# A four-layer diffusion backbone on eight cores: the last MLP tile and final norm in quarters, the first layer's norm and weight load rearranged

### What is the reference?

```python
for l in range(DEPTH):                       # DEPTH = 4
    h = rmsnorm(x, g_norm1[l]) * (1.0 + m[1]) + m[0]
    qa, ka, va, ..., gates = project(h, w_in[l], b_gate[l])
    ...                                      # three attention mixers, gated merge, output projection
    x = x + m[2] * merge(...)
    h2 = rmsnorm(x, g_norm2[l]) * (1.0 + m[4]) + m[3]
    x = x + m[5] * (square(relu(h2 @ w_ff1[l])) @ w_ff2[l])
y = rmsnorm(x, g_final)
```

### What was edited?

The last tile is computed as two 256-column accumulations, and residual, square, sum, root and outputs follow for each; their squares are not added on GpSimd but summed by a second matmul into the same bank. The sixteen outputs become eight of 512 columns for the first token half and eight pairs for the second, each pair holding two channel blocks of 256 columns, stored together. In the first layer VectorE makes the norms of the first half before the modulation, into a free part of the arena, and the scale and bias alternate between ScalarE and VectorE. The first query weights come in two column halves with a semaphore each. The waits for the two small matrices move to their first users, and the 512 KB load is issued after the first six stores instead of behind the tokens.

```diff
-    out += [("y", c, h) for c, h in HALVES]
+    out += [("y", c, 0) for c in range(8)]
+    out += [("y", c, 1, q) for q in range(2) for c in range(0, 8, 2)]
...
+        def first_norm(k):
+            return arena[:, OOFF + k * 1024:OOFF + (k + 1) * 1024].bitcast(F32)
...
                     b = (dst, l, "A")
-                    if j == 0 and h == 0:
+                    if b == ("q", 0, "A") and j == 0 and h == 0:
+                        pe.wait_ge(s_q0, 16)
+                    elif h == 0 and j == (2 if b == ("q", 0, "A") else 0):
                         wait_weights(pe, b)
...
-                        if h not in halves:
+                        if h not in halves and (l, h, k % 2) == (0, 0, 1):
+                            pe.wait_ge(HTV.sem, HTV.at(k))
+                        elif h not in halves:
                             pe.wait_ge(HTD.sem, HTD.at(l, 0, k, h))
...
+                if l == DEPTH - 1 and i == 15:
+                    pe_last_tile(pe, wv)
+                    return
...
+        def last_bank(q):
+            return (DENSE_NO[("E", DEPTH - 1, 7, 1)] + q) % 4
+
+        def pe_last_sum(pe, q):
+            if q:
+                pe.wait_ge(LND.sem, LND.at("N", DEPTH, 0, 0))
+            else:
+                pe.wait_ge(LND.sem, LND.at("N", DEPTH - 1, 1, 1))
+            pe.wait_ge(SQA.sem, SQA.at(DEPTH, 0, 6, 1))
+            pe.matmul(ps[:, 7 - q, 0:256], ones[:, :], sqb[:, 2, q * 256:(q + 1) * 256], start=True, stop=False)
+            pe.wait_ge(SQD.sem, SQD.at("N", DEPTH, 0, 7, 1, q))
+            pe.matmul(ps[:, 7 - q, 0:256], ones[:, :], sqb[:, 3, q * 256:(q + 1) * 256], start=False, stop=True).then_inc(
+                AUX.sem, AUX.done(("N", DEPTH, 0, 7, 1, q)))
+
+        def pe_last_tile(pe, wv):
+            for q in range(2):
+                if q:
+                    pe.wait_ge(EVD.sem, EVD.at(*DENSE[-4]))
+                for j in range(32):
+                    c0 = j * 1024 + 512 + q * 256
+                    mm = pe.matmul(ps[:, last_bank(q), 0:256], wv[:, j, :], arena[:, c0:c0 + 256], start=j == 0,
+                                   stop=j == 31)
+                    if q and j == 18:
+                        pe_last_sum(pe, 0)
+                mm.then_inc(MMD.sem, MMD.done(("E", DEPTH - 1, 7, 1, q)))
+            pe_last_sum(pe, 1)
...
-            pe.wait_ge(s_perm, 16)
-            pe.wait_ge(s_ident, 16)
...
-            for k in range(8):
+            for k in (0, 2, 4, 6):
                 act_affine(act, 0, 0, k, 0)
...
+        def dve_first_affine(dve, k):
+            if k == 1:
+                dve.wait_ge(MTD.sem, MTD.at(0, "a", 0))
+            dve.tensor_scalar(out=hT[:, k, 0:512], in0=first_norm(k), scalar1=modA[:, 0, k:k + 1],
+                              scalar2=mT[:, 0, k:k + 1], op0=ALU.mult, op1=ALU.add).then_inc(HTV.sem, HTV.done((k,)))
...
+        def dve_end(dve):
+            dve_last_residual(dve, 0)
+            dve_y(dve, 6, 0)
+            dve_y(dve, 7, 0)
+            dve_y_pair(dve, 0, 0)
+            dve_last_residual(dve, 1)
+            for k in (2, 4, 6):
+                dve_y_pair(dve, k, 0)
+            for k in (0, 2, 4, 6):
+                dve_y_pair(dve, k, 1)
...
             dve.wait_ge(s_sm, 16)
+            for k in range(8):
+                dve_xnorm(dve, 0, 0, k, 0)
             for b in range(4):
                 dve_mod(dve, 0, b, b, 0)
-            for k in range(8):
-                dve_xnorm(dve, 0, 0, k, 0)
+            for k in (1, 3, 5, 7):
+                dve_first_affine(dve, k)
...
+            if b == ("q", 0, "A"):
+                halves = [(wpart(b, 0, 8, 512)[:, :, c:c + 256],
+                           src.rearrange("p (k n) -> p k n", k=8)[:, :, c:c + 256]) for c in (0, 256)]
+                pool.dma_start(out=halves[0][0], in_=halves[0][1]).then_inc(s_q0, 16)
+                pool.dma_start(out=halves[1][0], in_=halves[1][1]).then_inc(w_a[sl], 16)
+                return
...
-            sp.wait_ge(s_x[3], 16)
-            sp.dma_start(out=raw[:, :, :].rearrange("p a b -> p (a b)"), in_=lqb_d[:, :]).then_inc(s_lq, 16)
...
             for i, n in enumerate(STAGE):
+                if i == 6:
+                    sp.dma_start(out=raw[:, :, :].rearrange("p a b -> p (a b)"), in_=lqb_d[:, :]).then_inc(s_lq, 16)
```

More of the change, by code:

```diff
@@ L476, in build @@
         HTD = tally("h_done")
+        HTV = tally("h_done_by_vector")
         EVA = tally("act_evicted")
@@ L510, in build @@
         s_st = [dsem(f"stored{i}") for i in range(NSTG)]
+        s_q0 = dsem("ld_first_q_half")
         def QT(mix, j, c0, c1):
@@ L652, in pe_rotate @@
                 pe.wait_ge(MTD.sem, MTD.at(l, "b", 3))
+            elif i == 0:
+                pe.wait_ge(s_perm, 16)
             pe.matmul(ps[:, 4 + i % 2, :], permb[:, :], tmpb[:, i % 2, :], start=True, stop=True).then_inc(
@@ L822, in pe_fill @@
                 mix, g = f.name
+                if l == 0:
+                    pe.wait_ge(s_ident, 16)
                 pe.wait_ge(AND.sem, AND.at("q", l, mix, g))
@@ L957, in tensor_program @@
                 pe_ffn(pe, l)
-            pe_added_sum(pe, DEPTH, 0, E_ORDER, 1)
         def act_square(act, l, w, order, i):
@@ L985, in act_rstd, with act_last_square, act_last_rstd @@
                 RSD.sem, RSD.done(("N", l, w, h)))
+        def act_last_square(act, q):
+            act.wait_ge(EVD.sem, EVD.at("E", DEPTH - 1, 7, 1, q))
+            act.wait_ge(SQA.sem, SQA.at(DEPTH, 0, 5, 1))
+            act.activation(out=sqb[:, 3, q * 256:(q + 1) * 256], in_=xT[:, 7, 512 + q * 256:768 + q * 256],
+                           func=AF.Square).then_inc(SQD.sem, SQD.done(("N", DEPTH, 0, 7, 1, q)))
+        def act_last_rstd(act, q):
+            act.wait_ge(AUX.sem, AUX.at("N", DEPTH, 0, 7, 1, q))
+            r = rs[:, 1, q * 256:(q + 1) * 256]
+            act.activation(out=r, in_=ps[:, 7 - q, 0:256], func=AF.Ln, bias=epsc[:, 0:1], scale=1.0 / D).then_inc(
+                LND.sem, LND.done(("N", DEPTH, 0, 1, q)))
+            act.wait_ge(LND.sem, LND.at("N", DEPTH, 0, 1, q))
+            act.activation(out=r, in_=r, func=AF.Exp, scale=-0.5).then_inc(RSD.sem, RSD.done(("N", DEPTH, 0, 1, q)))
         def act_affine(act, l, w, k, h):
@@ L992, in act_affine @@
             act.wait_ge(XND.sem, XND.at(l, w, k, h))
-            act.activation(out=hT[:, k, h * 512:(h + 1) * 512], in_=nf[:, k % 4, :], func=AF.Identity,
+            xn = first_norm(k) if (l, w, h) == (0, 0, 0) else nf[:, k % 4, :]
+            act.activation(out=hT[:, k, h * 512:(h + 1) * 512], in_=xn, func=AF.Identity,
                            bias=mT[:, par, w * 24 + k:w * 24 + k + 1],
@@ L1162, in act_ffn @@
                             act_affine(act, l + 1, 0, k, 0)
+                if l == DEPTH - 1 and i == 15:
+                    for q in range(2):
+                        act_last_square(act, q)
+                        act_last_rstd(act, q)
+                    return
                 act_square(act, l + 1, 0, E_ORDER, i)
@@ L1182, in scalar_program @@
                 act_ffn(act, l)
-            act_rstd(act, DEPTH, 0, 1)
         def dve_start(dve):
@@ L1237, in dve_xnorm @@
                 dve.wait_ge(RSD.sem, RSD.at("N", l, w, h))
+            if (l, w, h) == (0, 0, 0):
+                dve.tensor_tensor(out=first_norm(k), in0=xT[:, k, 0:512], in1=rs[:, 0, :], op=ALU.mult).then_inc(
+                    XND.sem, XND.done((l, w, k, h)))
+                return
             i = 8 * h + k
-            if i >= 4:
+            if i >= (12 if (l, w) == (0, 0) else 4):
                 dve.wait_ge(HTD.sem, HTD.at(l, w, (i - 4) % 8, (i - 4) // 8))
@@ L1495, in dve_ffn @@
             for i, (c, h) in enumerate(E_ORDER):
+                if l == DEPTH - 1 and i == 15:
+                    dve_end(dve)
+                    return
                 dve_residual(dve, l, "E", 40, c, h)
@@ L1500, in dve_ffn @@
                             dve_xnorm(dve, l + 1, 0, k, 0)
-                        else:
+                        elif k < 6:
                             dve_y(dve, k, 0)
@@ L1510, in dve_y, with dve_last_residual, dve_y_pair @@
                 FIN.sem, FIN.done(("y", k, h)))
+        def dve_last_residual(dve, q):
+            xs = xT[:, 7, 512 + q * 256:768 + q * 256]
+            dve.wait_ge(MMD.sem, MMD.at("E", DEPTH - 1, 7, 1, q))
+            dve.scalar_tensor_tensor(out=xs, in0=ps[:, last_bank(q), 0:256], scalar=mT[:, (DEPTH - 1) % 2, 47:48],
+                                     in1=xs, op0=ALU.mult, op1=ALU.add).then_inc(
+                EVD.sem, EVD.done(("E", DEPTH - 1, 7, 1, q)))
+        def dve_y_pair(dve, k, q):
+            name = ("y", k, 1, q)
+            if k == 0:
+                dve.wait_ge(RSD.sem, RSD.at("N", DEPTH, 0, 1, q))
+            wait_stage(dve, name)
+            for a in range(2):
+                y = dve.scalar_tensor_tensor(out=stage_of(name)[:, a * 256:(a + 1) * 256],
```

(26 more changed lines are left out.)

### What did one profiled run look like?

One profiled execution on the slowest core, in us unless ns is written; L12 is line 12 of the kernel. 1 busy time (PEld: TensorE's weight loads), 2 busy tenths in 40 slices (PEclk: granted clock), 3 DMA queues, 4 the chain that ended last, 5 costly groups with the idle time before them and its releaser, 6 DMA issues.

```text
span 2848.2 us, 57267 instructions; the slowest of 8 cores (2823.7 to 2848.2 us)
## 1 busy us (share of the span) xinstructions
PE 2697.5 (95%) x20592; PEld 1346.8 (47%) x20592; DVE 1345.1 (47%) x2282; ACT 1550.9 (54%) x1972; POOL 292.6 (10%) x404
## 2 busy tenths in 40 slices
PE   4899999999989999999998999999999899999998
PEld 1455544444445554444445555444444555444443
DVE  2665544541456464453165636454216664545412
ACT  4699842530469983252058997244216899525311
POOL 1100000201110000110211000020021000002011
PEclk9999999999999999999999999999999999999999
DMA  9665354444475544434438444444435741444442
GB/s 197 144 114 99 67 92 87 77 74 75 93 141 92 99 84 80 83 74 75 79 96 150 78 89 95 74 85 80 81 62 119 133 78 50 77 81 75 89 75 74
DMA packets 80109, 261.13 MB, mean 92 GB/s; under 512 B 21472, under 2 KB 31328, under 8 KB 60896
## 3 DMA queue, kind: packets, MB, share of 16 engines
q0 software_dynamic: 52864, 214.52, 43.2%
q1 hardware_dynamic: 26976, 42.94, 4.1%
HBM read 424.75 MB, written 41.94 MB: 164 GB/s over the span
## 4 chain that ended last, share of the span: by engine, by line
PE 80%; DMA 5%; ACT 5%; DVE 4%; issue 4%; POOL 1%; DVEq 0%; ACTq 0%; POOLq 0%; SPq 0%
PE psall L936 16%; PE psall L923 15%; PE psall L868 11%; PE psall L777 7%; PE psall L736 7%; PE psall L879 6%; PE psall L837 5%; DMA nf<-rbx 4%; PE psall L907 3%; PE psall L673 3%; PE psall L848 2%; ACT pring L1062 2%; ACT pring L1059 2%; PE psall L622 1%; DMA identb<-ident 1%
## 5 line engine op out<-in xcount | busy, mean ns | idle before, releaser
L1062 ACT ACTIVATE pring<-psall,sm_s 128x1024 bf16<-128x1024 f32 x464 | 503.4, 1121 | 49.8 <-PE psall L736 41.9
L923 PE MATMUL psall<-hT_s,wring 128*128 128x512 bf16 x2048 | 444.6, 379 | 4.6 <-ACT hT_s L993 4.6
L936 PE MATMUL psall<-arena,wring 128*128 128x512 bf16 x2048 | 443.3, 379 | 0.0
L777 PE MATMUL psall<-arena,pring 128*128 128x65 bf16 (+1 forms) x6784 | 406.6, 205 | 19.0 <-DVE pring L1290 5.8
L777 PEld LDWEIGHTS psall<-arena,pring 128*128 128x128 bf16 x6784 | 345.7, 98 | 158.3 <-issue 71.1
L1059 ACT ACTIVATE pring<-psall 128x1024 bf16<-128x1024 f32 x384 | 391.9, 1025 | 36.4 <-PE psall L736 31.0
L736 PE MATMUL psall<-arena 64*128 64x256 bf16 (+2 forms) x2688 | 336.6, 306 | 52.1 <-ACT pring L1062 36.6
L868 PE MATMUL psall<-hT_s,wring 128*128 128x512 bf16 x1536 | 364.9, 379 | 0.0
L1132 ACT ACTIVATE rf<-psall,sm_s 128x512 f32<-128x512 f32 x192 | 132.0, 687 | 354.8 <-PE psall L868 354.7
L976 ACT ACTIVATE sqb<-xT_s 128x512 bf16<-128x512 f32 x144 | 88.6, 626 | 427.8 <-DVE xT_s L1478 420.4
L923 PEld LDWEIGHTS psall<-hT_s,wring 128*128 128x128 bf16 x2048 | 200.3, 98 | 246.9 <-issue 7.5
(11 more groups left out here) (126 smaller groups left out, 2379.1 us busy)
## 6 DMA issues: line engine op xcount, KB each, us to landing
wring<-w_ff POOLq DMA_DIRECT2D x64, 1024.0 KB, 8.7
wring<-w_mod POOLq DMA_DIRECT2D x48, 1024.0 KB, 11.6
wring<-w_gb POOLq DMA_DIRECT2D x48, 768.0 KB, 8.0
wring<-w_qkv POOLq DMA_DIRECT2D x28, 1024.0 KB, 9.0
nv<-stage SPq DMA_DIRECT2D x72, 256.0 KB, 2.3
nkT<-stage SPq DMA_DIRECT2D x72, 256.0 KB, 2.4
wring<-w_o POOLq DMA_DIRECT2D x8, 1024.0 KB, 9.3
xT_s<-xT POOLq DMA_DIRECT2D x4, 1024.0 KB, 19.1
```

The source lines that it names most:

```text
L777: mm = pe.matmul(value_sums(mix, x, c % 4), pring[:, i % NP, x, e:e + 128], V_and_one(mix, kt, st.j, x), start=st.first and opens, stop=st ...
L923: mm = pe.matmul(bank(("F", l, j, h)), wv[:, k, j % 4 * 128:(j % 4 + 1) * 128], hT[:, k, h * 512:(h + 1) * 512], start=k == 0, stop=k == 7)
L936: mm = pe.matmul(bank(("E", l, c, h)), wv[:, j, :], arena[:, j * 1024 + h * 512:j * 1024 + (h + 1) * 512], start=j == 0, stop=j == 31)
L1062: act.activation(out=pring[:, i % NP, :, :], in_=ps[:, 2 * (i % 2):2 * (i % 2) + 2, :], func=AF.Exp, bias=smc("mb", st.col), scale=0.125). ...
```

### What were the times without the change?

| what | us |
|---|---|
| median of the timed runs | 2848.92 |
| profiled execution, its own time | 2849.25 |
| its span (slowest core; all cores 2823.7 to 2848.2) | 2848.2 |
| TensorE busy | 2697.5 (95%) |
| VectorE / ScalarE / GpSimd busy | 1345.1 / 1550.9 / 292.6 |
| first query weights, value weights: issued at | 21.61, 27.79 |
| a 512 KB load of small vectors: issued at, time to landing | 54.92, 12.5 |
| last dense matmul ends | 2834.34 |
| last output computed | 2845.39 |

### What was predicted before the run?

The prediction put both changed stretches on the path, the four layers between bound by TensorE and unchanged; 3 us at the start plus 3.7 at the end, less a little, gave 6.4 off 2848.9: 2842.5 us, range 2838.5 to 2847.5.

### What happened to the run time?

Run time stayed within half a per cent, down by 0.19%.

With the change the kernel took 2847.79 us (median of 23 runs, lowest 2843.21), beside 2852.32 us for the kernel before in 23 runs on the same chip. In some executions of every kernel one die runs at a lower clock and the time is up to some 400 us longer, so ratios are taken over the other executions alone. The ratio is 0.9981, with a 95% interval of 0.9973 to 0.9989: about 5.4 us less, between 3.1 and 7.7. Of the 2848.92 us that the forecast started from this makes 2843.5 us, inside its range; as a class it is a change within 0.2%, where the forecast thought a gain of over 0.2% likelier.

A forecast was written before the change was run, and what follows sets the result against it.

The forecast's parts named there:

- The end: Stretch after the last dense matmul, the last 14 us: computing it in quarters was to save a net 3.7 us.
- the GpSimd add: Addition of 1.15 us between square and sum at the kernel's end; leaving the chain was to save 1.3 with its gaps.
- five steps: Steps of 0.6 to 0.75 us in the chain after the last dense matmul, each to shrink by about 0.25, 1.3 together.
- eight outputs of 0.69 us: Final outputs from 2839.73 us, to become eight of about 0.4 us each, saving 2.3 us.
- VectorE being busy with the first pair: Cost set against the end's savings: VectorE still busy when the last tile ends, about 0.7 us.
- The start: First 75 us, up to the layers: earlier first projection, value weights and second-half affines were to save 3 us.
- value weights that come sooner: At the start: the weights, landing at 61.6 us, were to come perhaps 1.5 us sooner.
- waits for the second half's affines: At the start: TensorE's 1.7 us of waiting behind the value weights was to go, as those affines start earlier.
- halving the load of the query weights: At the start: half the block in by about 42.5 us, so TensorE starts about 3 us earlier.
- the way to the other side: Shorter rows land the halved load's second half later, pushing later loads back several us and eating the end's gain: 2851 us.
- the next gate: Value weights after the first projection: issued at 27.79, landing at 61.6, just where their first matmuls start, at 61.71.
- The late 512 KB load: Load that went ahead at 54.9 us leaves the start, so the value weights come perhaps 1.5 us sooner.

### Why was the prediction right in its total and wrong at the start?

**The main cause.** The gain is that of the end, where the last tile and the norm behind it go in two quarters. From the last dense matmul to the last instruction the kernel takes 9.68 us instead of 13.84 (mean of the 8 cores of each trace), 4.2 us less; with the new end alone, the start left as before, the time was 0.9974 of before (0.9957 to 0.9990), and with the new start alone 0.9995 (0.9983 to 1.0008), no difference that can be measured. The whole change measured 0.9981 (0.9973 to 0.9989). The mean span of the eight cores says the same, on a second chip: 2841.8 us before, 2836.2 with the new end alone, 2840.6 with the new start alone, each with a standard error of 0.6 to 0.8.

**The end: forecast 3.7 us, measured about 3.9.** The forecast took the GpSimd add off the chain, shrank five steps to half tiles and eight outputs of 0.69 us to eight of 0.40. Step by step it held, by means of the 8 cores. From the last residual to the first of the eight outputs behind it 2.8 us pass instead of 5.1: 2.4 us saved, forecast 2.6. The eight outputs take 3.35 us instead of 5.8: 2.5 saved, forecast 2.3. VectorE being busy with the first pair when the last tile ends was forecast at 0.7 us; the last residual starts 0.63 us behind the last dense matmul, against 0.11 before. The last store takes 0.1 us more. The last tile's matmuls in halves of 256 columns, with three sums among them, take 7.2 us instead of 6.9, and 4.2 less 0.3 is 3.9.

**The start: forecast 3 us, measured between nothing and a loss of about 1 us.** This is the step that failed. The forecast added up 1.5 us from value weights that come sooner and 1.7 us from waits for the second half's affines that go, and put nothing for the clock. Counted from the fourth modulation block to the rotation of the second token half, means of 8 cores: the value weights landed 1.1 us later and not 1.5 sooner (23.8 us instead of 22.7), their 16 matmuls took 2.2 us longer (5.8 instead of 3.7), and the 16 matmuls behind them, which had waited for the affines, took 3.0 us less (3.45 instead of 6.5). That is 0.3 us lost where 3 were forecast.

**Why the loads came late: short rows.** The forecast said that halving the load of the query weights is what counts, since half of the block would be in by 42.5 us and TensorE would start 3 us earlier. Both came nearly so: the half was in by about 43.5, and the first projection began 3.8 us behind the fourth modulation block instead of 6.8. But the halves were cut by columns, so the load was read in rows of 1 KB where it had longer ones: three times as many packets between 39 and 48 us (2298 instead of 768), and the time from the last modulation block to the identity behind the query weights grew from 6.3 to 8.5 us. With the weights loaded whole and all else of the change kept it was 6.4; with the same two loads cut by contracted blocks, in rows of 8 KB, it was 6.1. The loads behind on the queue moved with it, the value weights by 1.0 us against the whole load and 1.6 us against the cut by contracted blocks. The prediction had this as the way to the other side; what it missed is that this way was the likely one, and only its size, several us, was too much.

The Trainium skill, in "DMA: Bandwidth & Descriptors", section Specifications, puts the smallest transfer for line rate at 512 B. By that rule rows of 1 KB read and 512 B written would have cost nothing; the 8.5 us against 6.1 to 6.6 measured here say otherwise for this load, which also casts from 32 to 16 bits.

**The term that the prediction lacked: the clock.** It saw that the value weights were the next gate, and reckoned only with the wait. But TensorE, started earlier, ran dry before that gate: the rotary tables landed at 51.6 us instead of 48.5 and the last of the second token half at 57.9 instead of 54.9, and from 53 to 58 us it was busy for 2.5 us instead of 4.0 (means of 8 cores). The granted clock fell from 1.00 to 0.50, which is the level of 1.2 GHz, between 57.3 and 60.6 us, in all 8 cores before the wait for the value weights began. Then 2.7 to 3.6 us of that wait followed, and the clock rose again only 3.7 to 5.9 us behind the first value matmul. So the 16 matmuls behind the wait took 5.3 to 6.4 us instead of 3.45. With the wait filled by 16 matmuls on finished data the clock was 1.00 again when the weights came, they took 3.45 us, and the rotation came 7.8 us behind their landing instead of 9.4 (10.3 in the kernel before). The lower clock thus took back most of what the removed waits for the affines, forecast at 1.7 us and measured at 3.0, had given. The Trainium skill, in "TensorE: Matmul & The Clock Gate", section "Wait — 56ns, not 53.3ns?", gives 426.7 and 215.7 ns from one 512-column matmul to the next at the two levels; the trace agrees at both, with 16 in 3.45 us, 216 ns each, at the upper one and 427 ns from one to the next at the lower.

**The late 512 KB load: forecast 1.5 us for the value weights, measured about 0.6.** With it put back, the value weights landed 16.5 us behind the identity, beside 15.4 with the change; over all eight kernels the five with the late load have 15.4 to 16.5, the three with the early one 16.5 to 17.0. That kernel's time, 0.9997 of before (0.9985 to 1.0008), is worse than this explains, and its cause stays open.

**The sum.** Of the forecast 6.4 us the profiles account for 2.7: the mean span of the eight cores fell from 2838.8 to 2836.1. That is 4.2 at the end, less 0.3 in the last tile, less 1.3 at the first rotation of the second half, which comes at 73.3 instead of 72.0. Of that 1.3, 1.1 us were already there at the fourth modulation block, and not by the new start: the kernel with the old start and the new end had nearly the same delay (39.9 us, beside 40.05 with the change and 38.99 before), and all later traces lie at 39.9 to 40.4. So in the profiled execution of the kernel before the first loads came early, and without that the sum would be about 3.7 us, inside the measured 3.1 to 7.7 though below its middle. Where the rest of the 5.4 us lies, if it is there, was not found. That the total came so near the forecast is luck as far as the start goes: its 3 us are in no trace, and what the time shows beyond the end has no place yet.

### What carries over to other kernels?

A load split so that its first part comes sooner should be cut along its long rows: by contracted blocks it cost nothing (6.1 us instead of 6.3), by columns 2 us for the next load behind it and 1.0 to 1.6 us for the value weights. Before crediting an earlier start, look for every load that gates what follows, here the rotary tables, the second token half and the value weights: if they don't move, the time turns into waits, and the matmuls behind them run slower as well. At the end of a kernel, two quarters of the last tile let one quarter's outputs cover the other's chain of square, sum and root; VectorE is then busy to the last output, but the root is ready only 0.2 us before its first output of the second quarter, so fewer outputs ahead of it would gain no more than that; the eight behind it are what is left to shorten.

### What did the runs show of the hardware?

With the load issued by GpSimd from 32-bit HBM rows into 16-bit SBUF rows, 1 MB (as written) in rows of 1 KB took some 2 us more than in rows of 8 KB or more (8.2 to 9.1 us to the identity in four kernels, 6.1 to 6.6 in the other four), and the issue itself took longer on GpSimd, 0.90 us for each half against 0.53 for the half in rows of 8 KB. With the change TensorE was busy for 2.5 us from 53 to 58 us, in gaps and bursts, and its clock fell between 57.3 and 60.6 us, ahead of the long wait; in the kernel before it was busy for 4.0 us of them and stayed at 1.00 until 63 us or later in every core. The lower clock cost 1.5 to 2.9 us on 16 matmuls, about as much as the wait for their weights.
